# A three-block fp32 kernel: the condition's Silu, the semaphore clears, a copy of x and the router's product change their places

## What was changed

Five edits, all of order and place; the arithmetic stays.

- The condition's Silu moves from the head of ScalarE's turn to behind the norm's last copy.
- The semaphores at the end of each layer are cleared by five engines, a fifth each, where GpSimd cleared all.
- The copy of x to `x_kept` leaves the kernel's start and is issued in the middle of each layer, behind the second load of the condition.
- The mixer and the experts stage keep their semaphores apart and share no names, so the clears and the second barrier between them go. The router's weights, its constants and the last gain are loaded early in the mixer.
- The router's product is made at the mixer's end, tile by tile as h2 comes, followed by the sigmoid. The turn of h2 into rows, its copies (all on ScalarE now, into a part of `hT` that is free) and its store move to the head of the experts stage; `shared_up` of the second to fourth tile moves back by one place, and the gathers wait for the rows' store.

```diff
@@ -354,6 +354,7 @@
                         elif st[0] == "cond_again":
                             sp_.wait_ge(s["silu_done"], GZ0)
                             sp_.dma_start(cond_late, cond_in[:, 0:1024]).then_inc(s["cond_late_in"], 16)
+                            sp_.dma_start(xs[0], x).then_inc(s["x_copy"], 16)
                             sp_.dma_start(wlru[:].rearrange("p j g n -> p (j g n)"),
                                           lru_w[bass.ds(layer, 1)].rearrange("a p n -> p (a n)")).then_inc(s["lru_in"], 16)
                         elif st[0] == "proj" and st[1] + 3 == at_slot and at_slot < NPROJ:
@@ -362,7 +363,7 @@
                     for j in range(at_slot, NSLOT):
                         if j == NPROJ + RING - 1:
                             sp_.wait_ge(s["proj_mm"], NPROJ)
-                            sp_.wait_ge(xs_in, 16)
+                            sp_.wait_ge(s["x_copy"], 16)
...
@@ -734,6 +735,8 @@
                         for k in range(KD):
                             act.wait_ge(s["h_ready"], k + 1)
                             af(x_high[:, k, :], hT[:, k, :], ACT.Copy).then_inc(s["h_high"], 1)
+                        act.wait_ge(s["cond_in"], 16)
+                        af(condb, condb, ACT.Silu).then_inc(s["cond_a"], 1)
 
                     def weights_high(i):
 
...
@@ -886,8 +889,6 @@
                         act.wait_ge(s["lru_v"], 3 * (j + 1))
                         af(lm[:, j, :], lm[:, j, :], ACT.Sqrt).then_inc(s["lru_a"], 1)
 
-                    act.wait_ge(s["cond_in"], 16)
-                    af(condb, condb, ACT.Silu).then_inc(s["cond_a"], 1)
                     do = {"norm": norm, "soft": soft, "spread": spread, "cond_again": cond_again, "proj": proj, "decay": decay, "l2sum": l2sum, "u": u, "wn": wn,
                           "value": value, "state": state, "latsum": latsum, "lrugate": lrugate, "lrudecay": lrudecay, "lruscan": lruscan}
                     for name, *args in PLAN:
...
@@ -1292,9 +1293,29 @@
 
             nc.all_engine_barrier()
             with nc.Block() as block:
+                @block.sync
+                def _(sp_):
+                    for one_sem in allsems[0::5]:
+                        sp_.sem_clear(one_sem)
+
+                @block.tensor
+                def _(pe):
+                    for one_sem in allsems[1::5]:
+                        pe.sem_clear(one_sem)
+
+                @block.scalar
+                def _(act):
+                    for one_sem in allsems[2::5]:
+                        act.sem_clear(one_sem)
+
+                @block.vector
+                def _(dve):
+                    for one_sem in allsems[3::5]:
+                        dve.sem_clear(one_sem)
+
                 @block.gpsimd
                 def _(pool):
-                    for one_sem in allsems:
+                    for one_sem in allsems[4::5]:
...
@@ -1519,6 +1540,9 @@
                 sp_.dma_start(maskb, const2[:, Z_MB:Z_CF]).then_inc(s["maskb_in"], 16)
                 sp_.wait_ge(s["ctx_add"], KD - 1)
                 sp_.dma_start(crossb, const2[:, Z_CB:NCONST2]).then_inc(s["crossb_in"], 16)
+                sp_.dma_start(rc[:, 0:NROUTE], route).then_inc(s["route_in"], 16)
+                sp_.dma_start(rw[:], router_w).then_inc(s["route_in"], 16)
+                sp_.dma_start(fn[:], cols2[:, B_FN2:B_FN2 + 8]).then_inc(s["route_in"], 16)
                 n_mixer = SW1
                 with sp_.Fori(1, n_mixer // RING2) as i:
                     for r in range(RING2):
@@ -1526,13 +1550,6 @@
                         sp_.wait_ge(s["slot_used"], i * RING2 + (r + 1 - RING2))
                         sp_.dma_start(ring[:, r, :], stream2[bass.ds(i * RING2 + r, 1)].rearrange("a p n -> p (a n)")
                                       ).then_inc(w_ready[r], 16)
-
-                for c in range(CH):
-                    sp_.wait_ge(s["turn_v"], c + 1)
-                    sp_.wait_ge(s["turn_a"], c + 1)
-                    sp_.dma_start(h2rows[c * P:(c + 1) * P, :], mixed[:, 2 * c:2 * c + 2, :].rearrange("p a n -> p (a n)")
-                                  ).then_inc(s["rows_out"], 16)
-                sp_.wait_ge(s["rows_out"], 16 * CH)
 
             @block.tensor
             def _(pe):
...
@@ -1744,16 +1761,13 @@
                 norm_columns(nc, s, bank, one, sums[:, 0, :], CH, 0).then_inc(s["norm_sum"], 1)
                 pe.wait_ge(s["norm_rec"], 2)
                 norm_rows(pe, nc, s, bank, ident, 3, hr, CH, 5)
-                for c in range(CH):
-                    if c:
-                        pe.wait_ge(s["turn_v"], c)
-                        pe.wait_ge(s["turn_a"], c)
-                    for k in range(KD):
-                        if c == 0:
-                            pe.wait_ge(s["h_ready"], 2 * KD + k + 1)
-                        last = nc.tensor.transpose(bank4[2 + k // 4][:, k % 4, :], h2T[:, k, c * P:(c + 1) * P], ident)
-                        if k % 4 == 3:
-                            last.then_inc(s["turn_mm"], 1)
+                pe.wait_ge(s["route_in"], 48)
+                for k in range(KD):
+                    pe.wait_ge(s["h_ready"], 2 * KD + k + 1)
+                    for c in range(CH):
+                        last = mm(bank[c][:, 0:NE], h2T[:, k, c * P:(c + 1) * P], rw[:, k * NE:(k + 1) * NE], start=(k == 0),
+                                  stop=(k == KD - 1))
+                last.then_inc(s["logit_mm"], 1)
 
             @block.scalar
             def _(act):
...
@@ -1904,9 +1918,8 @@
                 for k in range(KD):
                     act.wait_ge(s["h_scaled"], 2 * KD + k + 1)
                     af(h2T[:, k, :], h2T[:, k, :], ACT.Identity, bias=mod[:, M_SHIFT2 + k, 0:1]).then_inc(s["h_ready"], 1)
-                for c in range(CH):
-                    act.wait_ge(s["turn_mm"], 2 * c + 2)
-                    af(mixed[:, 2 * c + 1, :], bank[3], ACT.Copy).then_inc(s["turn_a"], 1)
+                act.wait_ge(s["logit_mm"], 1)
+                af(sums[:, 0, 0:CH * NE].rearrange("p (c e) -> p c e", c=CH), ps[:, 0:CH, 0:NE], ACT.Sigmoid)
 
             @block.vector
             def _(dve):
@@ -2142,20 +2155,11 @@
                 dve.wait_ge(s["norm_row"], 4)
                 for k in range(KD):
                     step("h_scaled", v.scalar_tensor_tensor(h2T[:, k, :], XT(k), g2n[:, k:k + 1], bank[5], ALU.mult, ALU.mult))
-                for c in range(CH):
-                    dve.wait_ge(s["turn_mm"], 2 * c + 1)
-                    step("turn_v", v.tensor_copy(mixed[:, 2 * c, :], bank[2]))
 
         nc.all_engine_barrier()
-        with nc.Block() as block:
-            @block.gpsimd
-            def _(pool):
-                for one_sem in list(s.values()) + w_ready:
-                    pool.sem_clear(one_sem)
-        nc.all_engine_barrier()
-
-
-def experts(nc, stream2, route, router_w, cols2, up_w, down_w, xT, sums, CST, mod, hT, hT_at, h2rows, rows, out):
+
+
+def experts(nc, stream2, up_w, down_w, xT, sums, CST, mod, hT, hT_at, rw, rc, fn, h2rows, rows, out, sems):
 
 
     ctx = ExitStack()
...
@@ -2251,6 +2253,9 @@
 
         fsum = y[:, 0, 0:S]
 
+        def row_buf(c):
+            return hT[:, 4 * (c % 2):4 * (c % 2) + 4, 0:NC_]
+
 
 
         def later(i, u, n):
...
@@ -2269,12 +2274,12 @@
         with nc.Block() as block:
             @block.sync
             def _(sp):
-                sp.dma_start(rc[:], route).then_inc(s["small_in"], 16)
-                sp.dma_start(rw[:], router_w).then_inc(s["small_in"], 16)
-                sp.dma_start(fn[:], cols2[:, B_FN2:B_FN2 + 8]).then_inc(s["small_in"], 16)
                 for j in range(6):
                     sp.dma_start(shw[:, j, :], stream2[SW1 + j]).then_inc(s["shared_in"], 16)
-
+                for c in range(CH):
+                    sp.wait_ge(s["turn_a"], 2 * (c + 1))
+                    sp.dma_start(h2rows[c * P:(c + 1) * P, :].rearrange("p (a n) -> p a n", a=4), row_buf(c)
+                                 ).then_inc(turned_out[c], 16)
                 sp.wait_ge(s["route_v"], N_ROUTE)
                 n = nc.sync.value_load(last_group[0:1, 0:1], min_val=MINB // UN - 1, max_val=MAXB // UN - 1) + 1
                 for b in range(UN):
...
@@ -2321,12 +2326,12 @@
                 mm = nc.tensor.matmul
 
                 for c in range(CH):
-                    if c == 0:
-                        pe.wait_ge(s["small_in"], 48)
+                    if c >= 2:
+                        pe.wait_ge(s["turn_a"], 2 * (c - 1))
                     for k in range(KD):
-                        last = mm(bank[0][:, c * NE:(c + 1) * NE], h2T[:, k, c * P:(c + 1) * P],
-                                  rw[:, k * NE:(k + 1) * NE], start=(k == 0), stop=(k == KD - 1))
-                last.then_inc(s["logit_mm"], 1)
+                        last = nc.tensor.transpose(bank4[5 - 2 * (c % 2) + k // 4][:, k % 4, :], h2T[:, k, c * P:(c + 1) * P], ident)
+                        if k % 4 == 3:
```

(52 more changed lines are left out.)

## The computation

```python
# first block, two layers (DEPTH = 2)
for l in range(DEPTH):
    h = rmsnorm(x, norm_gain); proj = h @ w_in
    o_a = gated_delta_rule(...) ; o_b = causal_attention(...) ; o_c = rg_lru(...)
    x = x + concatenate([o_a, o_b, o_c]) @ w_out

# second block, one layer
mod_x = silu(c) @ ada_w + ada_b ; mod_c = silu(c_ctx) @ ada_w + ada_b
sh1, sc1, g1, sh2, sc2, g2 = split(mod_x, 6)
hx = modulate(rmsnorm(x, norm1_g), sh1, sc1)
x = x + g1 * mixer_merge(att_x, ret_x, rg_x, ...)
h2 = modulate(rmsnorm(x, norm2_g), sh2, sc2)
scores = sigmoid(h2 @ router_w)                 # 512 x 64
...                                             # top 4 of 8 groups, top 8 experts, weights, sort by expert
yb = (silu(xb @ w1[e]) * (xb @ w3[e])) @ w2[e]  # blocks of 128 gathered rows of h2
x = x + g2 * (routed + (silu(h2 @ sw1) * (h2 @ sw3)) @ sw2)
return rmsnorm(x, final_norm_g)
```

## Where the time went without the edit

| | |
|---|---|
| time, median of 3 runs | 2705.04 us (2701.82 to 2714.32) |
| profiled execution | 2707.13 us, span 2705.3 us |
| granted TensorE clock, mean | 0.935 |
| TensorE (PE) busy | 2444.1 us (90%) |
| VectorE (DVE) busy | 1466.0 us (54%) |
| ScalarE (ACT) busy | 1104.7 us (41%) |
| GpSimd (POOL) busy | 341.7 us (13%) |
| DMA moved | 405.89 MB, mean 150 GB/s |

### One profiled run, no edit

One profiled execution on the slowest core, in us unless ns is written; L12 is line 12 of the kernel. 1 busy time (PEld: TensorE's weight loads), 2 busy tenths in 40 slices (PEclk: granted clock), 3 DMA queues, 4 the chain that ended last, 5 costly groups with the idle time before them and its releaser, 6 DMA issues. The chain is left out here.

```text
span 2705.3 us, 32217 instructions
## 1 busy us (share of the span) xinstructions
PE 2444.1 (90%) x10798; PEld 1780.7 (66%) x10798; DVE 1466.0 (54%) x2401; ACT 1104.7 (41%) x1749; POOL 341.7 (13%) x352
## 2 busy tenths in 40 slices
PE   4899999999579999999969998997899999999985
PEld 3678976458467898644857764374666766766755
DVE  4676624453467753345345456444666666666646
ACT  3521234322262223432232434121366766766650
POOL 0000000220000000022000000000133433433420
PEclk8889999999689999999979998896999999999998
DMA  4122213103212231310331110002799999999957
GB/s 177 54 95 97 99 55 117 55 9 109 88 47 106 83 116 55 117 55 8 108 116 59 70 47 0 1 31 90 273 353 359 356 352 349 358 358 356 360 191 271
DMA packets 88527, 405.89 MB, mean 150 GB/s; under 512 B 18752, under 2 KB 22976, under 8 KB 69952
## 3 DMA queue, kind: packets, MB, share of 16 engines
q1 hardware_dynamic: 68544, 370.82, 37.1%
q0 software_dynamic: 19872, 33.60, 3.3%
HBM read 399.11 MB, written 46.14 MB: 165 GB/s over the span
## 5 line engine op out<-in xcount | busy, mean ns | idle before, releaser
L2748 DVE TENSOR_TENSOR weights_low<-expert_weights,weights_high 128x1024 fp32r<-128x1024 f32 x272 | 327.2, 1223 | 159.6 <-ACT weights_high L2500 159.3
L2500 ACT ACTIVATE weights_high<-expert_weights 128x1024 fp32r<-128x1024 f32 x272 | 288.0, 1060 | 123.7 <-PE ps L2393 104.0
L421 PE MATMUL bank<-x_high,half_high 128*128 128x512 f32 x608 | 254.3, 418 | 23.6 <-ACT x_high L736 12.5
L442 PE MATMUL bank<-mixed_high,half_high 128*128 128x512 f32 x608 | 248.6, 413 | 1.6 <-DVE mixed_high L964 1.6
L2414 PE MATMUL ps<-expert_weights,gT 128*128 128x512 f32 x544 | 246.1, 595 | 1.5 <-ACT gT L2516 1.5
L424 PE MATMUL bank<-x_high,ring_low 128*128 128x512 f32 x608 | 247.2, 407 | 0.0
L2391 PE MATMUL ps<-weights_high,xb_parts 128*128 128x512 f32 x544 | 243.1, 447 | 3.1 <-DVE xb_parts L2754 3.1
L2392 PE MATMUL ps<-weights_low,xb_parts 128*128 128x512 f32 x544 | 216.2, 397 | 0.0
L2393 PE MATMUL ps<-weights_high,xb_parts 128*128 128x512 f32 x544 | 216.1, 397 | 0.0
L972 DVE TENSOR_TENSOR ring_low<-ring,half_high 128x512 fp32r<-128x512 f32 x152 | 101.8, 689 | 161.2 <-ACT half_high L747 160.2
L2414 PEld LDWEIGHTS ps<-expert_weights,gT 128*128 128x128 f32 x544 | 98.0, 190 | 100.3 <-issue 98.5
(11 more groups left out here) (508 smaller groups left out, 4732.2 us busy)
## 6 DMA issues: line engine op xcount, KB each, us to landing
expert_weights<-in_expert_up SPq DMA_DIRECT2D x68, 2048.0 KB, 11.5
ring<-in_stream SPq DMA_DIRECT2D x160, 512.0 KB, 3.5
expert_weights<-in_expert_down SPq DMA_DIRECT2D x68, 1024.0 KB, 7.0
lat<-in_ada SPq DMA_DIRECT2D x48, 512.0 KB, 4.4
expert_weights<-expert_rows SPq DMA_DIRECT2D x8, 2048.0 KB, 19.9
xT<-x_kept SPq DMA_DIRECT2D x2, 2048.0 KB, 8.2
x_kept<-xT SPq DMA_DIRECT2D x8, 512.0 KB, 3.8
expert_weights<-in_stream SPq DMA_DIRECT2D x6, 512.0 KB, 6.8
```

The costliest lines, as they stand in the source:

```text
L421: ins = mm(b, weight_high(i, k), x_high[:, k, :], start=(k == 0), stop=False)
L442: last = mm(b[:], wh, x_low[:, k, :], start=False, stop=(k == KD - 1))
L2500: af(hup[:, cols], wup[:, u % UN, cols], ACT.Copy).then_inc(s["hup_a"], 1)
L2748: v.tensor_tensor(lup[:, u % UN, cols], wup[:, u % UN, cols], hup[:, cols], ALU.subtract).then_inc(s["lup_v"], 1)
```

## A guess before measuring

The prediction took serial stretches, where one wait at a time sets the time and TensorE stands still, as what the change shortens: 16 + 11 + 5 - 3 + 17 = 46 us less, so 2659 us, range 2644 to 2674.

## Measured

Faster: a run takes 1.4% less time than it did.

The changed kernel takes 2665.2 us (median; 2663.0 to 2668.4), the kernel before 2704.0 us in the same comparison: 38.8 us less, a ratio of 0.9856 with a 95% interval of 0.9835 to 0.9876.

The account below looks back on a forecast made before the run.

Parts of the forecast that it names:

- Layer start: Start of both layers: with Silu behind the norm, the norm's root starts 8 us earlier in each, 16 us in all.
- Clears: End of each layer: five engines cut about 7 us of GpSimd's 91 clears to 1.5, saving 5.5 per layer, 11 in all.
- Kernel start: Kernel's start: without the 2 MB copy of x ahead of the masks, VectorE's 5.6 us wait for them goes, 5 us less.
- 3 us charged for the copy of x inside the layers: Both layers: the copy of x comes back beside weight loads, charged as 3 us more.
- the strongest way to a slower kernel: Copy delays projections' weights up to 15 us per layer, late shared weights eat the 17: 2703 us; same 0.04, slower 0.02.
- Mixer to experts: Between mixer and experts: router's product follows h's rows, routing starts 22 us earlier, 5 given back, 17 us less.
- 5 us forecast for what now stands ahead of the position product: Head of the experts stage: transposes and the shared weights' load ahead of the position product give back 5 us.

## Review

### Why the prediction was right, and where its terms missed

The main cause of the 38.8 us (2704.0 to 2665.2 us) is that waits in the serial stretches between the stages were taken away while the work stayed. TensorE was busy for 2444.1 us before and 2442.4 us after. Two parts are the largest. The condition's Silu, put alone behind the norm on the kernel before, made the kernel 17.4 us faster (2704.7 to 2687.3 us; interval 12 to 25 us). The part from the mixer to the experts (the router's product beside the norm's rows, no clears, no second barrier) gave 18.4 us alone (interval 12 to 24 us), of which its trace shows 15.7; the trace of the whole change shows 12.6 for it.

- **Layer start, 16 us forecast.** The prediction said that ScalarE's wait for the condition and its Silu hold the norm's root, and that all of it would be saved. The root moved by 8.7 us in the first layer and 8.0 in the second, 16.7 together, and with the Silu alone moved the kernel took 17.4 us less, so it reaches the end. Right. Put back at the head in the changed kernel, the Silu cost only 8.0 us, in four executions that lay up to 12 us apart. The timeline of ScalarE at the changed kernel's start shows that the Silu's own table load stayed short:

```profile
25.43 1.28 ACT L739 ACT_TABLE_LOAD   x1
...
26.73 1.91 ACT L739 ACTIVATE arena<-arena 128x2048 f32<-128x2048 f32 x1
```

  In these rows of the changed kernel's start the load takes 1.28 us and the Silu follows 1.30 us behind the load's start. The Trainium skill, "ScalarE: Activation LUTs", section "What ACT_TABLE_LOAD costs", states about 1.28 us for the load and about 2.66 us with the drain for a switch. The trace agrees on the load and shows no drain behind it here; the measurement decides.

- **Clears, 11 us forecast, 8.8 found.** TensorE's idle stretch at the end of a layer fell from 15.5 to 11.1 us, and went back to 15.5 us with GpSimd clearing alone. The prediction split a gap of 12.3 us between the layers by estimate, took 7 us of it for the 91 clears and saved 5.5. 73 clears fewer in a row gave 4.4 us, some 60 ns each, so 91 of them are about 5.5 us. The step was right, its size a quarter too large.

- **Kernel start, 5 us less, and 3 us charged for the copy of x inside the layers.** The masks were cast at 12.7 to 13.0 us in the five profiles without the copy at the start and at 18.1 to 18.3 us in the three with it. What this edit alone is worth in the time wasn't run. The charge was wrong: the copy, issued at 168.7 us, cost nothing that can be seen. The windows view (length, busy time of TensorE, weight load, VectorE, ScalarE, GpSimd, then granted clock, DMA share, GB/s) of the first layer, each from 0.8 us ahead of its first low-half product to the same instruction near the layer's end, first of the changed kernel with the copy in it, then of the kernel before:

```profile
43.10:502.30 459.20, 427.86 (x2124) 337.28 (x2123) 247.47 (x434) 164.17 (x279) 21.41 (x20) 0.93 0.26 89
```

```profile
57.10:516.70 459.60, 429.52 (x2123) 338.46 (x2123) 247.55 (x433) 165.47 (x280) 21.41 (x20) 0.93 0.24 84
```

  459.2 us in the changed kernel, 459.6 in the kernel before, both at a granted clock of 0.93. In the second layer, whose copy was issued at 837.8 us, the same stretch (from the first low-half product itself) took 459.8 us in the changed kernel and 456.8 before, at a granted clock of 0.93 and 0.94; with the Silu put back and the copy still in the layer it took 456.8 us at 0.94, so the 3.0 us aren't the copy's. At the kernel's start VectorE waits for the masks, queued behind the copy. In the layer the DMA engines are busy for a quarter of the time, and the weights are asked for ahead of need. That also settles the strongest way to a slower kernel that the prediction named, a hold of up to 15 us in each layer: it didn't come.

- **Mixer to experts, 17 us forecast, 12.6 found between the two traces.** The forecast of the routing's start was exact: 22 us earlier, 22.1 measured. What it gave back was too small in the sum: 5 us forecast for what now stands ahead of the position product (the turn of h2 and the wait for the shared expert's weights), 9.5 measured up to `dst_all`, which the gathers wait for. The position product was placed rightly. But the same row of TensorE also holds the last shared products, and the routing's last products, the slots', stand behind these. Before, that row started 0.8 us ahead of the routing, after the change 8.7 us behind it, since all 3 MB of shared weights had to land first; the slots' products followed the row's start by 32.8 us before and by 34.0 after. So they came 10.6 us later against the routing, and `dst_all` 9.5.

  Two more profiles have the same code in this part: with the Silu back at the head of the turn the row started 6.4 us behind the routing and `dst_all` came 55.3 us behind it, with only the part from mixer to experts changed these were 8.1 and 56.6 us, where the whole change has 8.7 and 59.7. So 5.0 and 6.4 us were given back there, near the forecast's 5. From the start of h's scaling to `dst_all` the four profiles with this part as changed took 80.7, 80.6, 77.6 and 76.2 us, the three with it as before 93.3, 93.2 and 92.8: 12 to 17 us less, so the forecast lies at the upper end.

  With a semaphore for each 512 KB slot of the shared weights the row started 7.2 us earlier than in the changed kernel's profile, but `dst_all` only 3.6 us earlier, since TensorE now stood 3.6 us waiting for VectorE's routing chain and then took 16.55 us for the last shared products, at a granted clock of 0.84, where it had taken 14.00 at 1.00. That `dst_all`, 56.1 us behind the routing's start, lies between the 55.3 and 56.6 us just told, and though this kernel took 2656.9 us, 8.3 less than the changed one, the rest of the 8.3 us has no place in the trace. So the row's late start delays the slots' products, but how much of the loss an earlier start wins back isn't shown.

- **The sum.** Forecast 46 us, the steps found 43.5, the time 38.8. The 3 us charged for a copy that cost nothing hid part of the clears and the mixer, which were taken 2 and 4 us too large; that the total came nearer than these two terms was luck. In the profiled spans 4.8 us of the steps don't arrive. They lie in stretches whose work is the same in both kernels: 3.6 us in the second layer behind its norm (660.5 us at a granted clock of 0.93 after, 656.9 at 0.94 before) and 3.2 us in a stretch of the mixer with 313 products (110.8 us at 0.81 after, 107.6 at 0.84 before), while others gave some back. The kernel with the part from mixer to experts as it was took 103.9 us in that stretch of the mixer, at 0.88, 6.9 less than the changed one. The Trainium skill, "TensorE: Matmul & The Clock Gate", section "What's actually happening", states that the clock is half or full by how busy the engine has lately been, and that the cold part varies between runs of one kernel. The granted clocks of 0.81, 0.84 and 0.88 for the same 313 products, in three kernels, agree with the second; how the clock follows the load wasn't tested here. Whether the change itself pushes more work to the low clock stays open: with the Silu, the clears, or the part from mixer to experts put back the time rose by 8.0, 6.0 and 7.1 us where the steps say 16.7, 8.8 and 12.6, which would fit an execution of the whole change that was 4 to 5 us slower than its steps, but the scatter between executions is as large.

The direction held, the time came out 6 us above the forecast (2659 us, 2665.2 measured), and the range of 2644 to 2674 us held it.

### What to carry to other kernels

Look at the seams between stages, not at the busy shares: a setup instruction with a wait of its own at the head of an in-order engine, a row of clears on one engine, and a large copy ahead of a transfer that is needed first cost 8 us, 4.4 us and 5.4 us here, and taking them away needed no faster instruction. When a chain is started earlier, compare the start of every other row that feeds the same result, since the one that moved least holds the gain back: here the routing moved by 22 us and the shared products by 12.6. An effect under half a per cent is better read between the same two instructions of two traces, with the granted clock beside it, than from the times alone.

### What the runs showed of the hardware

- A semaphore clear took some 60 ns, an estimate from 4.4 us for 73 fewer in a row (TensorE idle for 15.49 us with GpSimd clearing all, for 11.08 us with five engines clearing a fifth each).
- The same 313 products of the mixer took between 103.9 and 110.8 us in three kernels, at a mean granted clock of 0.88 and 0.81. Where the clock of a stretch was the same, its length agreed within some tenths of a us (459.2 and 459.6 us at 0.93, 456.8 and 456.8 us at 0.94).
- A copy of 2 MB within the device's memory, issued ahead of a 1 MB transfer at the kernel's start, held it up by 5.4 us (VectorE's cast of it at 18.10 against 12.72 us). In the middle of a layer, with the DMA engines busy for 0.26 of the time, the same copy held up nothing that can be seen (459.2 against 459.6 us).
